# The product with w_out in Strassen form, two of four block sums by accumulating DMAs

**Profiler page.** The page is one execution under the profiler, slowest core; times in us unless marked ns, Lnnn a source line. Parts: engine busy times, 40 slices in busy tenths (PEclk is TensorE's granted clock), DMA queues, the critical chain, the costliest instruction groups (busy, mean ns, idle before and its releaser), DMA issues.

```text
span 1046.3 us, 18490 instructions
## 1 busy us (share of the span) xinstructions
PE 1025.5 (98%) x7252; PEld 836.6 (80%) x7252; DVE 779.8 (75%) x1276; ACT 491.6 (47%) x834; POOL 97.9 (9%) x166
## 2 busy tenths in 40 slices
PE   7999999999999999999999999999999999999997
PEld 7767888888888888878888887788887887788886
DVE  7989787878786968787676877764569789989234
ACT  7764636363636363544353433444457346346222
POOL 6200000000010101010101010011100110000111
PEclk9999999999999999999999999999999999999999
DMA  7221111111120202121312122228323584455233
GB/s 276 51 81 63 42 61 42 62 37 67 24 80 21 81 22 82 41 82 52 101 41 91 61 91 81 71 96 296 116 98 101 203 319 161 165 198 173 80 101 131
DMA packets 36630, 105.65 MB, mean 101 GB/s; under 512 B 4640, under 2 KB 4640, under 8 KB 36544
## 3 DMA queue, kind: packets, MB, share of 16 engines
q1 hardware_dynamic: 22352, 66.14, 19.4%
q0 software_dynamic: 8528, 27.31, 7.2%
q10 hardware_dynamic: 5664, 11.02, 3.0%
HBM read 79.28 MB, written 25.17 MB: 100 GB/s over the span
## 4 chain that ended last, share of the span: by engine, by line
PE 80%; DVE 13%; issue 3%; ACT 2%; DMA 1%; POOL 0%; SPq 0%; DVEq 0%; ACTq 0%
PE acc L1372 59%; PE acc L1259 8%; PE levels L1425 2%; DVE w_lo L1687 2%; PE miscs L1447 1%; PE miscs L1459 1%; PE miscs L1458 1%; DVE r_lo L2240 1%; PE acc L1317 1%; PE miscs L1259 1%; PE levels L1259 1%; DVE att L1841 1%; DVE qx L1860 1%; DMA pt_in<-part_spill 1%; PE miscs L1465 1%
## 5 line engine op out<-in xcount | busy, mean ns | idle before, releaser
L1372 PE MATMUL acc<-r_hi,w_hi 128*128 128x512 f32 x1112 | 308.2, 399 | 4.6 <-ACT second L837 1.7
L1372 PE MATMUL acc<-r_lo,w_hi 128*128 128x512 f32 x1112 | 305.0, 393 | 0.5 <-DVE r_lo L2240 0.4
L1372 PE MATMUL acc<-r_hi,w_lo 128*128 128x512 f32 x1112 | 298.5, 390 | 0.5 <-DVE w_lo L1687 0.5
L1372 PEld LDWEIGHTS acc<-r_lo,w_hi 128*128 128x128 f32 x1112 | 206.5, 188 | 50.2 <-issue 4.9
L1372 PEld LDWEIGHTS acc<-r_hi,w_lo 128*128 128x128 f32 x1112 | 208.6, 188 | 45.6 <-DVE w_lo L1687 1.0
L1372 PEld LDWEIGHTS acc<-r_hi,w_hi 128*128 128x128 f32 x1112 | 201.6, 188 | 49.8 <-ACT second L837 3.1
L752 ACT ACTIVATE w_hi<-sum 128x512 fp32r<-128x512 f32 x156 | 97.8, 628 | 164.8 <-DVE sum L1721 86.2
L1687 DVE TENSOR_TENSOR w_lo<-sum,w_hi 128x512 fp32r<-128x512 f32 x156 | 106.2, 685 | 58.8 <-ACT w_hi L752 58.5
L1687 DVE TENSOR_TENSOR w_lo<-raws,w_hi 128x512 fp32r<-128x512 f32 x120 | 82.0, 686 | 57.1 <-ACT w_hi L752 57.0
L752 ACT ACTIVATE w_hi<-raws 128x512 fp32r<-128x512 f32 x120 | 74.6, 624 | 25.8 <-PE acc L1372 23.4
L837 ACT ACTIVATE second<-acc,bias 128x512 f32<-128x512 f32 x31 | 21.2, 683 | 57.7 <-PE acc L1372 57.5
(11 more groups left out here) (301 smaller groups left out, 1365.5 us busy)
## 6 DMA issues: line engine op xcount, KB each, us to landing
raws<-in_wstream SPq DMA_DIRECT2D x88, 512.0 KB, 3.6
xin<-in_x SPq DMA_DIRECT2D x8, 512.0 KB, 6.3
a_spill<-gt POOLq DMA_DIRECT2D x16, 256.0 KB, 3.5
c_spill<-pg POOLq DMA_DIRECT2D x16, 256.0 KB, 2.7
stage<-a_spill ACTq DMA_DIRECT2D x4, 1024.0 KB, 14.0
smh_spill<-zq POOLq DMA_DIRECT2D x16, 256.0 KB, 2.4
gate_in<-smh_spill SPq DMA_DIRECT2D x16, 256.0 KB, 5.6
part_spill<-zq POOLq DMA_DIRECT2D x16, 256.0 KB, 5.7
```

Of the source, the lines that this page charges most:

```text
L1372: ins = pe.matmul(bank[:, :], weights, moving, start=n == 0 and i in (0, 1, 5 if p < EARLY else 3), stop=n == 3 * KH - 1, skip_group_check ...
```

**Starting point.**

| what | before |
|---|---|
| time, median of 3 runs | 1047.91 us (1047.73 to 1049.25) |
| span of the profiled execution | 1046.3 us |
| TensorE busy | 1025.5 us (98%), 7252 matmuls |
| VectorE busy | 779.8 us (75%) |
| ScalarE busy | 491.6 us (47%) |
| GpSimd busy | 97.9 us (9%) |
| DMA | 105.65 MB, mean 101 GB/s |

**Task.**

```python
def reference(x, meta_tokens, norm_w, w_in, b_in, lb_logits, hg_norm_w, pool_w, pool_scale,
              w_down_hg, w_down_pool, w_out, final_norm_w):
...
        merged = jax.nn.sigmoid(m_hg) * y_hg + jax.nn.sigmoid(m_pool) * y_pool
        z = z + (merged @ w_out[l].astype(f32)).astype(z.dtype)
    return rms_norm(z, final_norm_w)[:, N_META:]
```

**Patch.** The product with w_out becomes four more pairs (OUT to OUT + 3, the last named FINAL), each of 256 tokens by all 1024 columns, in the same seven-product form; the first two (LATE) are interleaved product by product. The blocks of m are now the weight side (sums of token blocks by VectorE, w_hi by ScalarE, w_lo by VectorE) and w_out's seven block sums are the stage operands. Each of the seven is loaded from HBM by a 1 MB DMA into the place of a low operand that the last pair has used; two of them then get -B12 added by an accumulating DMA from SBUF, and two are finished by VectorE. The residual of three pairs is added by accumulating DMAs of 256 KB; that of FINAL by VectorE. Rows are normalised in place and stored from there. In the diff, cut to its core, the two DMA queues come first, then ScalarE, TensorE and VectorE.

```diff
+OUT = N_PAIRS
+FINAL = OUT + 3
+LATE = (OUT, OUT + 1)
+OUT_BLOCKS = ((4, 5), (6, 7), (0, 1), (2, 3))
+OUT_SLOT = {0: 0, 1: 1, 5: 2, 3: 3, 2: 4, 4: 5, 6: 6}
...
+ORDER += [(p, i) for i in (0, 1, 5, 3, 2, 4, 6) for p in LATE]
+ORDER += [(OUT + 2, i) for i in range(PRODUCTS)]
+ORDER += [(FINAL, i) for i in (0, 1, 2, 3, 5, 4, 6)]
...
+            def out_operand(dst, h, n):
+
+                b = 2 * N_PAIRS + 4 * n + 2 * h
+                return sp.dma_start(dst.rearrange("p (b k) c -> p b (k c)", b=2), wstream[b:b + 2].rearrange("b p c -> p b c"))
+
+            def load_slot(slot):
+
+                h, n = ((0, 0), (1, 0), (1, 1), (0, 0), (1, 1), (1, 1), (1, 0))[slot]
+                sp.wait_ge(S["mm_done"], POS[LAST, slot] + 1)
+                out_operand(r_lo_f[slot][:, :, :], h, n).then_inc(out_loaded[slot], 16)
...
+                if n == 1 and p == P_DP + 1:
+                    for x in range(4):
+                        sp.wait_ge(part_stored[x], 64)
+                    out_operand(b12_out[:, :, :], 0, 1).then_inc(S["out_b12_loaded"], 16)
+            load_merge(12)
+            load_merge(13)
+            load_slot(0)
+            load_merge(14)
+            load_slot(1)
+            load_slot(2)
+            load_merge(15)
+            for slot in range(3, 7):
+                load_slot(slot)
...
+            def residual(p, n, t):
+
+                x, rows = QUARTERS.index((n, t)), out_block(p, n)
+                if x < 3:
+                    pool.wait_ge(S["added"], ADDED[p, (11, 22, 12)[x]])
+                else:
+                    pool.wait_ge(S["c21_done"], p + 1)
+                pool.dma_start(z[p, n, t][:, :], tokens[rows * P:(rows + 1) * P, t * HALF:(t + 1) * HALF],
+                               accum_op=ALU.add).then_inc(res_added[x][p % 2], 16)
...
+            def add_negated(slot, added):
+
+                pool.wait_ge(out_loaded[slot], 16)
+                pool.wait_ge(S["out_b12_negated"], 1)
+                pool.dma_start(r_lo_f[slot][:, :, :], b12_out[:, :, :], accum_op=ALU.add).then_inc(added, 16)
+
+            add_negated(3, S["out_v5_added"])
+            add_negated(5, S["out_v7_added"])
+            residual(OUT, 0, 0)
+            residual(OUT + 1, 0, 0)
...
+            def out_operand_high(slot):
+
+                if slot < 3:
+                    act.wait_ge(out_loaded[slot], 16)
+                elif slot in (3, 5):
+                    act.wait_ge(S["out_v5_added"] if slot == 3 else S["out_v7_added"], 16)
+                else:
+                    act.wait_ge(S["out_sum_made"], 1 if slot == 4 else 2)
+                act.activation(r_hi[slot][:, :, :], r_lo_f[slot][:, :, :], ACT.Copy).then_inc(S["r_hi"], 1)
...
-            for v in range(2 * CHUNKS):
-                n, t = v // CHUNKS, T_ORDER[v % CHUNKS]
...
-                for k in (0, 1, 2, 3, 4, 5, 7, 6):
...
-                    ins = three(out_bank(v)[:, :], (m_hi[k][:, s], m_lo[k][:, s]),
-                                (wo_hi[n][:, k, :], wo_lo[n][:, k, :]), k == 0, k == 6)
-                ins.then_inc(S["out_mm"], 1)
+            for p, i in ORDER[N_PAIRS * PRODUCTS:]:
+                product(p, i)
...
+            def out_operand_low(slot):
+                dve.wait_ge(S["r_hi"], 14 + slot + 1)
+                dve.tensor_tensor(r_lo[slot][:, :, :], r_lo_f[slot][:, :, :], r_hi[slot][:, :, :].bitcast(F32), ALU.subtract) \
+                    .then_inc(S["r_lo"], 1)
+
+            def out_sum(slot):
+
+                dve.wait_ge(out_loaded[slot], 16)
+                v = r_lo_f[slot][:, :, :]
+                if slot == 4:
+                    dve.wait_ge(S["out_v5_added"], 16)
+                else:
+                    dve.wait_ge(S["out_sum_made"], 1)
+                dve.scalar_tensor_tensor(v, r_lo_f[3 if slot == 4 else 4][:, :, :], -1.0, v, ALU.mult, ALU.subtract) \
+                    .then_inc(S["out_sum_made"], 1)
...
+            low(POS[OUT, 5])
+            for s in (S3, S1, S2, S4):
+                token_sum(OUT + 1, s)
+            out_operand_low(2)
+            low(POS[OUT + 1, 5])
+            add_11(OUT)
+            low(POS[OUT, 3])
+            out_sum(4)
+            low(POS[OUT + 1, 3])
+            out_operand_low(3)
+            add_11(OUT + 1)
+            low(POS[OUT, 2])
+            low(POS[OUT + 1, 2])
+            out_sum(6)
+            late_fifth(OUT)
+            out_operand_low(4)
+            low(POS[OUT, 4])
+            late_fifth(OUT + 1)
+            low(POS[OUT + 1, 4])
+            add_12(OUT)
+            out_operand_low(5)
...
+            add_22(FINAL)
+            add_residual(1, 1)
+            final_quarter()
+            scale_from_root(7)
+            weigh_left(7)
+            write_right(7)
```

More of the change, by code:

```diff
@@ L85 @@
 ADD_ORDER += [(p, c) for p in range(2, N_PAIRS) for c in (11, 22, 12)]
+ADD_ORDER += [(p, c) for c in (11, 12, 22) for p in LATE]
+ADD_ORDER += [(OUT + 2, 11), (OUT + 2, 22), (OUT + 2, 12), (FINAL, 11), (FINAL, 12), (FINAL, 22)]
 ADDED = {key: n + 1 for n, key in enumerate(ADD_ORDER)}
@@ L88 @@
 COPY_ORDER += [(p, c) for p in range(2, N_PAIRS) for c in (1, 2, 5)]
+COPY_ORDER += [(p, c) for c in (1, 5, 2) for p in LATE]
+COPY_ORDER += [(p, c) for p in (OUT + 2, FINAL) for c in (1, 2, 5)]
 COPIED = {key: n + 1 for n, key in enumerate(COPY_ORDER)}
@@ L314, in hybrid_block @@
[L314 to L321, removed]
+        mm = at("mm", [P, NK, SEQ], F32, work)
@@ new lines, in hybrid_block, with behind @@
+        m = [mm[:, n, :] for n in range(NK)]
+        b12_out = at("b12_out", [P, KH, HALF], F32, side)
+        out_sums = [at(f"out_sum{n}", [P, HALF], F32, ring_at + RING * 4096 + 2048 * n) for n in range(4)]
+        out_second = at("out_second", [P, HALF], F32, ring_at + RING * 4096 + 8192)
+        out_fifth = at("out_fifth", [P, HALF], F32, ring_at + RING * 4096 + 10240)
+        fnw = at("fnw", [P, D], F32, side)
+        zsq = at("zsq", [P, HALF], F32, side + 4096)
+        def behind(n):
+            return work + (32768 + 2048 * n if n < 4 else 49152 + 2048 * (n - 4))
@@ new lines, in right_of @@
+        def right_of(k):
+            return work + 4096 * k + 2048
+        z_at = {(OUT, 0, 0): behind(0), (OUT, 0, 1): behind(1), (OUT, 1, 0): behind(2), (OUT, 1, 1): behind(3),
+                (OUT + 1, 0, 0): behind(4), (OUT + 1, 0, 1): behind(5),
+                (OUT + 1, 1, 0): right_of(0), (OUT + 1, 1, 1): right_of(1),
+                (OUT + 2, 0, 0): right_of(2), (OUT + 2, 0, 1): right_of(3),
+                (OUT + 2, 1, 1): right_of(4), (OUT + 2, 1, 0): right_of(5),
+                (FINAL, 0, 0): right_of(6), (FINAL, 0, 1): right_of(7),
+                (FINAL, 1, 1): behind(0), (FINAL, 1, 0): behind(1)}
@@ L322, in hybrid_block @@
+        z = {key: at(f"z{key[0]}{key[1]}{key[2]}", [P, HALF], F32, place) for key, place in z_at.items()}
+        xr_at = {(1, 0): behind(2), (1, 1): behind(3), (0, 0): behind(4), (0, 1): behind(5)}
+        xr = {key: at(f"xr{key[0]}{key[1]}", [P, HALF], F32, place) for key, place in xr_at.items()}
         z_ss = at("z_ss", [P, 2, CHUNKS], F32, work + 53248)
@@ L381, in sum_made, with sums_of, tokens_of_m, in_blocks @@
         def sum_made(p, s):
+            if p >= OUT:
+                return sums_before(p) + (S3, S1, S2, S4).index(s) + 1
             return EARLY_SUMS.index((p, s)) + 1 if p < EARLY else sums_before(p) + SUM_MADE[s]
+        def sums_of(p):
+            return sums_early if p == 1 else out_sums if p in (OUT + 1, FINAL) else sums
+        def tokens_of_m(p, n, h):
+            t = out_block(p, n)
+            return mm[:, h * KH:(h + 1) * KH, t * P:(t + 1) * P]
+        def in_blocks(v):
+            return v.rearrange("p (k t) -> p k t", k=KH)
+        def m_count(p, h):
+            return max(M_MADE[k, out_block(p, 0) // 4] for k in range(h * KH, (h + 1) * KH))
+        def slot_of(p, i):
+            return OUT_SLOT[i] if p >= OUT else i
         def bank_of(p, i):
@@ L553, in _ @@
                 load_raw(b)
-                if n == 1 and P_DH <= p < N_PAIRS:
+                if n == 1 and P_DH <= p:
                     for u in range(1 if gate_first else 0, 4):
@@ L557, in _ @@
                             load_gate(4 * (p - P_DH) + u)
-                        elif p < LAST or u < 2:
+                        else:
                             load_merge(4 * (p - P_DP) + u)
-            for n, t in enumerate(T_ORDER):
-                sp.wait_ge(S["row_right_done"], n + 1)
[L562 to L565, removed]
+                if n == 1 and p == P_DP + 1:
[11 more added lines that the diff above has]
+                load_slot(slot)
+            for n, (p, blk) in enumerate(ROWS):
+                t = out_block(p, blk)
+                if n == 4:
+                    for k in range(2):
+                        sp.wait_ge(left_stored[k], 32)
+                        sp.wait_ge(right_stored[k], 32)
+                    for r, c in ((0, 0), (0, 1), (1, 1), (1, 0)):
```

(272 more changed lines are left out.)

317 lines of the change are left out of this document (107 added, 210 removed).

**Effect.** New time over old: 1.0179, so slower.

The changed kernel takes 1067.01 us (median, 1065.67 to 1067.5) against 1048.06 us: ratio 1.0179, 95% interval 1.0164 to 1.0193. It is 19 us slower where 6.4 us less were forecast (1041.5 us).

What follows compares the result with a forecast made beforehand. TensorE was taken to bound the w_out product, with VectorE abreast: 1047.9 - 10.7 (matmuls) + 3 (lost abreast) + 1 (end) = 1041.2 us. Predicted 1041.5 us, range 1036.5 to 1049 us.

Steps and rivals of the forecast that it cites:

- TensorE bounded the old product without a break: Product with w_out, 953.92 to 1039.66 us: TensorE bounds it, 81.61 us of matmuls without a break at granted clock 1.00.
- Strassen's form takes 48 of its matmuls away: Product with w_out: 336 matmuls in place of 384, the 48 that go all on the path, saving 10.7 us.
- about 77 us of work beside 75 us of TensorE: New w_out pairs: VectorE's low parts, sums, additions, residuals, norms and stores take about 77 us, TensorE's matmuls 75 us.
- the two engines run abreast at a loss of 3 us in some 75 us: New w_out pairs: VectorE and TensorE work side by side, costing 3 us; an existing stage change lost 1.1, then 0.7 us.
- the clock: Product with w_out: granted clock noted as 1.00 before the change; the sum has no term for a slower one.
- the two accumulating DMAs of 1 MB hide: w_out operands: accumulating DMAs should cost nothing, the first result being needed some 24 us after its load may start.
- The one way to slower that was named: w_out operands: accumulating DMAs over 20 us each, in turn, delay products and VectorE's queue: 1054 us; slower overall given 0.15.
- the end after the last matmul: Kernel's end, 6.6 us before: a weighting and additions queued on VectorE ahead of it add 1 us.

**Why the prediction was wrong.**

The main cause: TensorE waited 20.4 us for results of ScalarE and VectorE, 19.2 us of it for copies and additions of 0.6 to 0.7 us each, and lost 8.5 us more by a slower clock behind these waits; both together outweigh the 10.9 us of matmuls that the Strassen form saves. For the two longest waits, 13.0 us together, the trace shows a copy that was ready and stood behind other work in ScalarE's list. With nothing but the order of instructions changed on these two engines, in six places, the kernel went from 1067.01 to 1050.65 us.

- Right: TensorE bounded the old product without a break, and Strassen's form takes 48 of its matmuls away. 10.7 us were forecast, from 85.7 us for all 384 matmuls of the old product, counted from 953.92 us. That start was misread: the row of the chain at 953.92 us is the eighth matmul, and seven had run from 951.76 us. At 0.2267 us each, the rate of the old product's long run, it is 10.9 us, so the slip cost 0.2 us.
- Right in amount, wrong in use: VectorE was put at about 77 us of work beside 75 us of TensorE. Its instructions for this product add up to about 78 us, and it was indeed full in places, 9.88 us of 10 from 990 to 1000 us. But TensorE ran through that stretch without idle time, and stood still where VectorE was half empty (6.29 us of 10 from 950 to 960 us, 2.32 from 1040 to 1050 us).
- The step that failed: that the two engines run abreast at a loss of 3 us in some 75 us. It was 20.4 us of waits and 8.5 us of slow clock. The 3 us were read from an earlier passage between stages, and only as an amount of work. What counted was who waits in which order. At the start of the product, a copy of 0.58 us by ScalarE that frees a bank was ready at 953 us and ran at 960.30 us, behind a high part that needs VectorE. VectorE had itself waited for ScalarE, which stood behind a 1 MB load and operands of 1.9 us each, and had then made a low operand of 2.28 us first. In the last pair, a copy ready at about 1036.3 us ran at 1043.59 us, behind the scaling of a finished row block, which nothing but the store needs. With ScalarE's copies in the last two pairs put ahead of the row blocks alone, the kernel took 1059.63 us; with the start of the product reordered alone, 1062.77 us; with both, 1057.54 us; with one more copy and one more addition put ahead at the end, 1050.65 us, while the kernel before took 1047.57 us beside it. The Trainium skill ("TensorE: Matmul & The Clock Gate", Part 1) says of ScalarE and VectorE that their queues are strictly first in, first out. The trace agrees: ScalarE idles for 4.53 us in front of the high part while the copy behind it is ready.
- Put at nothing: the clock. The granted clock, 1.00 through the old product, fell to 0.66 from 960 to 970 us, after TensorE had stood for 5.02 us, and to 0.56 from 1040 to 1050 us, after 7.95 us. A product of 12 matmuls then took 5.29 us in place of 2.72 us; the granted clock over it was 0.50, the lower of the two levels, 1.2 in place of 2.4 GHz. The Trainium skill ("TensorE: Matmul & The Clock Gate", Part 1) says of the clock gate that it is at half rate or at full rate and never between. The trace agrees: durations nearly double, and a mean like 0.66 is over a stretch with both in it.
- Right: the two accumulating DMAs of 1 MB hide. The one way to slower that was named, that they take over 20 us each, one after the other, did not happen: they took 10.8 to 11.0 us, overlapped, and had landed before their results were read. Without them the kernel took 1065.52 us, 1.5 us less, with intervals that overlap.
- Nearly right: the end after the last matmul, put at 1 us more. From VectorE's first instruction behind it to the end of the span it is 7.1 us against 6.6 us, so 0.5 us more.

What stays after the reordering is 9.9 us of waits, 5.4 us of them for low operands of VectorE. With 6.9 us of VectorE's work in the two interleaved pairs and two hand-offs left out as well, the kernel took 1047.98 us, no faster than before the change. The last wait of 2.6 to 3.1 us is for the addition that frees the bank of the very last product. It stands behind the finishing of earlier row blocks on VectorE; whether order would remove that too was not tried. A transfer may have a share in it: in the reordered kernel VectorE stood 4.6 us in this passage until the residual of the last pair had landed. Nor was the kernel run with the w_out loads or the residuals' accumulating DMAs taken away: ScalarE stood 2.68 and 2.19 us for two of the loads ahead of the first long wait, and how much of that wait is their late landing stays open.

**What to carry to other kernels.**

Busy time per engine does not price a rewrite that turns one long accumulation into many short ones with copies between: go through each hand-off that frees a bank, and look what stands ahead of it in that engine's list, and what that waits for. Put copies and additions that release TensorE ahead of norms, stores and stage conversions that are not needed yet. Then look again at what TensorE waits for: with the start reordered it waited 3.59 us for a low operand instead. Add to each long wait of TensorE the slower work behind it: here 20.4 us of waits brought 8.5 us more.

**What the runs showed of the hardware that was not expected.**

- Behind a wait of TensorE of 1.97 us (matmuls again from 1017.10 us) the clock was low in the changed kernel: granted 0.61 until 1021.50 us, and 4.44 us for the next product in place of 2.72 us. In the kernel with the start reordered, a wait of 2.12 us (up to 1012.74 us) had full clock behind it, granted 1.00, with 1.03 us to the next four matmuls and then 0.91 us; so had one of 3.14 us in the kernel with less work for VectorE. So the length of one wait does not tell it.
- Seven 1 MB loads with merges and accumulations beside them took 7.8 to 17.0 us from issue to landing, median 11.0 us; the core moved 364 and 424 GB/s in the two stretches from 940 to 960 us:

```profile
DMA to landing us min/median/max: 7.8/11.0/17.0
```
